# Attention: the cached-page units in halves, one a slot, and the copy of turned weights between the two lanes' sigmoids

## The edit

Each unit is worked as two halves, one a lane, in two slots of the pair: places 3, 4, 6, 7, 9, 10 in place of 2, 5, 8, and 2, 3, 4, 5, 6, 7, 9, 10 in place of 2, 5, 8, 10. A unit that stands at a step of the sampled sequences keeps both halves there. The semaphore counts halves. On ScalarE the copy of the turned weights stands between the sigmoids of lane 0 and those of lane 1.

```diff
-        for n, place in enumerate((2, 5, 8) if phase < 2 else (2, 5, 8, 10)):
-            units[own[place]] = at + n
+        for n, place in enumerate((3, 4, 6, 7, 9, 10) if phase < 2 else (2, 3, 4, 5, 6, 7, 9, 10)):
+            units[own[place]] = (at + n // LANES, n % LANES)
...
             def load_unit(u):
-                wait(sp, unit_used, u - 1)
+                wait(sp, half_used, LANES * (u - 1))
...
-            def gates_of(i):
+            def gates_of(i, e):
                 s = ATT[i]
-                if i >= 3:
+                if e == 0 and i >= 3:
                     act.wait_ge(turned, TURN["weights", i - 3] + 1)
-                if i >= 2:
+                if e == 0 and i >= 2:
                     act.wait_ge(a_done, LANES * (i - 1))
-                for e in range(LANES):
-                    z = lane_bank(i, e)[:, 0:s.width]
+                z = lane_bank(i, e)[:, 0:s.width]
...
             for slot in range(SLOTS):
                 if slot < NATT:
-                    gates_of(slot)
+                    gates_of(slot, 0)
                 for event in transposed_in(slot):
                     if event[0] != "outputs":
                         copy_turned(event)
...
+                if slot < NATT:
+                    gates_of(slot, 1)
                 i = attended(slot)
...
-            def page_scores(u):
+            def page_scores(u, e):
                 pe.wait_ge(page_in[u % 2], 16 * PAGES * (u // 2 + 1))
                 if b == 0:
-                    pe.wait_ge(ps_done, LANES * PART_STEP[group, half + 1] + LANES)
-                for e in range(LANES):
-                    for i in range(4):
-                        j = 4 * e + i
-                        last = mm(...)
-                last.then_inc(unit_used, 1)
+                    pe.wait_ge(ps_done, LANES * PART_STEP[group, half + 1] + e + 1)
+                for i in range(4):
+                    j = 4 * e + i
+                    last = mm(...)
+                last.then_inc(half_used, 1)
...
-                if slot in UNIT_AFTER:
-                    u = UNIT_AFTER[slot]
+                if slot in HALF_AFTER:
+                    u, e = HALF_AFTER[slot]
                     if u % 16 < 8:
-                        page_scores(u)
+                        page_scores(u, e)
                     else:
-                        page_values(u)
+                        page_values(u, e)
```

More of the change, by code:

```diff
@@ L110, in attention_steps @@
         at = 16 * group + (0, 4, 8, 12)[phase]
-        for n, place in enumerate((2, 5, 8) if phase < 2 else (2, 5, 8, 10)):
-            units[own[place]] = at + n
+        for n, place in enumerate((3, 4, 6, 7, 9, 10) if phase < 2 else (2, 3, 4, 5, 6, 7, 9, 10)):
+            units[own[place]] = (at + n // LANES, n % LANES)
     return steps, units
-ATT, UNIT_AFTER = attention_steps()
+ATT, HALF_AFTER = attention_steps()
 NATT = len(ATT)
@@ L123 @@
 PART_STEP = {(s.group, s.part): i for i, s in enumerate(ATT) if s.sample}
-LAST_UNIT = {u // 16: i for i, u in UNIT_AFTER.items() if u % 16 == 15}
+LAST_UNIT = {u // 16: i for i, (u, e) in HALF_AFTER.items() if u % 16 == 15 and e == LANES - 1}
 def transposed_in(slot):
@@ L339, in yoco_step @@
         page_in = [sem("page_in0"), sem("page_in1")]
-        unit_used = sem("unit_used")
+        half_used = sem("half_used")
         qblk_done = sem("qblk_done")
@@ L557, in _ @@
             load_slab(1)
-            sp.wait_ge(unit_used, UNITS)
+            sp.wait_ge(half_used, LANES * UNITS)
             for k in range(KT):
@@ L915, in _ @@
             act.wait_ge(qblk_done, 1)
-            def gates_of(i):
+            def gates_of(i, e):
                 s = ATT[i]
-                if i >= 3:
+                if e == 0 and i >= 3:
                     act.wait_ge(turned, TURN["weights", i - 3] + 1)
-                if i >= 2:
+                if e == 0 and i >= 2:
                     act.wait_ge(a_done, LANES * (i - 1))
-                for e in range(LANES):
-                    z = lane_bank(i, e)[:, 0:s.width]
[L926 to L929, removed]
-                    else:
[L931 to L938, removed]
+                z = lane_bank(i, e)[:, 0:s.width]
+                if not s.sample:
+                    act.wait_ge(z_done, LANES * ORDINAL[i] + e + 1)
+                    head = 2 * s.pair + e
+                    plus, minus = biasB[:, head:head + 1], nbias[:, head:head + 1]
+                else:
+                    if s.part == 2:
+                        act.wait_ge(new_scores, LANES * s.group + e + 1)
+                    else:
+                        act.wait_ge(half_used, LANES * (16 * s.group + (3 if s.part == 1 else 7)) + e + 1)
+                    plus, minus = sbias[:, e:e + 1], nsbias[:, e:e + 1]
+                nc.scalar.activation(remain(i)[:, e, CHUNK - s.width:CHUNK], z, ACT.Sigmoid, bias=minus, scale=-1.0)\
+                    .then_inc(s_ready, 1)
+                nc.scalar.activation(weights[:, i % 3, e, 0:s.width], z, ACT.Sigmoid, bias=plus).then_inc(ps_done, 1)
             def copy_turned(event):
@@ L987, in _ @@
                     group = ATT[slot - 1].pair // 4
-                    act.wait_ge(unit_used, 16 * (group + 1))
+                    act.wait_ge(half_used, LANES * 16 * (group + 1))
                     for e in range(LANES):
@@ L1435, in _ @@
                     if s.sample and s.part == 0 and s.group == 0:
-                        dve.wait_ge(unit_used, 8)
+                        dve.wait_ge(half_used, LANES * 8)
                         query_blocks(1)
@@ L1831, in page_scores, with page_values @@
                 if b == 0:
-                    pe.wait_ge(ps_done, LANES * PART_STEP[group, half + 1] + LANES)
-                for e in range(LANES):
-                    for i in range(4):
-                        j = 4 * e + i
-                        last = mm(bank[6 + e][32 * i:32 * i + 32, :], qblk[:, j, b, :],
-                                  pages[:, u % 2, :, j * P:(j + 1) * P], start=b == 0, stop=b == 3)
-                last.then_inc(unit_used, 1)
-            def page_values(u):
+                    pe.wait_ge(ps_done, LANES * PART_STEP[group, half + 1] + e + 1)
+                for i in range(4):
+                    j = 4 * e + i
+                    last = mm(bank[6 + e][32 * i:32 * i + 32, :], qblk[:, j, b, :],
+                              pages[:, u % 2, :, j * P:(j + 1) * P], start=b == 0, stop=b == 3)
+                last.then_inc(half_used, 1)
+            def page_values(u, e):
                 group, n = u // 16, u % 16 - 8
@@ L1845, in page_values @@
                 if n == 0:
-                    pe.wait_ge(ps_done, LANES * PART_STEP[group, 0] + LANES)
+                    pe.wait_ge(ps_done, LANES * PART_STEP[group, 0] + e + 1)
                     pe.wait_ge(copied, TURN["weights", PART_STEP[group, 0]] + 1)
[L1848 to L1860, removed]
+                for g in range(PAGES):
+                    for i in range(4):
+                        j = 4 * e + i
+                        last = mm(bank[6 + e][32 * i:32 * i + 32, b * P:(b + 1) * P],
+                                  sT[:, FULL * half + g, e, 32 * i:32 * i + 32],
+                                  pages[:, u % 2, g, j * P:(j + 1) * P], start=half == 0 and g == 0, stop=False)
+                if half == 1:
+                    for i in range(4):
+                        j = 4 * e + i
+                        last = mm(bank[6 + e][32 * i:32 * i + 32, b * P:(b + 1) * P],
+                                  nT[0:TS, e, 32 * i:32 * i + 32], vn[:, j * P:(j + 1) * P], start=False, stop=True)
+                last.then_inc(half_used, 1)
             def prompt_values(i):
@@ L1888, in _ @@
                 elif slot < NATT:
-                    page_scores(16 * ATT[slot].group + (3 if ATT[slot].part == 1 else 7))
+                    for e in range(LANES):
+                        page_scores(16 * ATT[slot].group + (3 if ATT[slot].part == 1 else 7), e)
                 for event in transposed_in(slot):
```

## The computation

```python
def sb_block(q, k, v, bias, q_pos, k_pos):
    z = jnp.einsum('bqhd,bkhd->bhqk', q, k) / math.sqrt(SB_HEAD_DIM)
    z = z + bias[None, :, None, None]
    mask = (k_pos[None, :] < q_pos[:, None])[None, None]
    log_1mb = jnp.where(mask, jax.nn.log_sigmoid(-z), 0.0)
    tail = lax.cumsum(log_1mb, axis=3, reverse=True) - log_1mb
    log_a = jnp.where(mask, jax.nn.log_sigmoid(z) + tail, -jnp.inf)
    a = jnp.exp(log_a)
    return jnp.einsum('bhqk,bkhd->bqhd', a, v)
```

## Baseline

| what | before |
|---|---|
| median of 3 runs | 3426.22 us (3425.96 to 3435.81) |
| the profiled execution | 3428.07 us, span 3426.3 us |
| TensorE busy | 3167.6 us, 92% of the span |
| VectorE busy | 1773.7 us, 52% |
| ScalarE busy | 740.3 us, 22% |
| slices 23 to 28 of 40 (85.7 us each), TensorE busy, tenths | 8 8 8 8 9 8 |
| the same slices, VectorE busy, tenths | 3 1 8 8 7 8 |

### Its profile

One profiled execution on the slowest core, in us unless ns is written; L12 is line 12 of the kernel. 1 busy time (PEld: TensorE's weight loads), 2 busy tenths in 40 slices (PEclk: granted clock), 3 DMA queues, 4 the chain that ended last, 5 costly groups with the idle time before them and its releaser, 6 DMA issues. The chain is left out here.

```text
span 3426.3 us, 59942 instructions
## 1 busy us (share of the span) xinstructions
PE 3167.6 (92%) x24506; PEld 2991.7 (87%) x24506; DVE 1773.7 (52%) x2568; ACT 740.3 (22%) x1267; POOL 998.0 (29%) x642
## 2 busy tenths in 40 slices
PE   6999999979999999998899888878999999999985
PEld 6888888869999999998899845556999999999985
DVE  4665656575444444456613188786254344434565
ACT  3111111122000000021301076665030000000221
POOL 5122221212332323224322323232233232323232
PEclk9999999989999999999999999999999999999997
DMA  3111111101111111112222555454111111111112
GB/s 101 45 45 45 39 51 39 45 26 44 43 49 43 48 44 45 46 56 61 66 96 87 198 182 194 174 207 177 43 44 48 44 46 45 44 48 43 57 54 75
DMA packets 72526, 247.52 MB, mean 72 GB/s; under 512 B 11058, under 2 KB 15154, under 8 KB 71986
## 3 DMA queue, kind: packets, MB, share of 16 engines
q1 hardware_dynamic: 64594, 221.15, 20.0%
q10 hardware_dynamic: 7776, 24.11, 1.9%
HBM read 218.88 MB, written 26.35 MB: 72 GB/s over the span
## 5 line engine op out<-in xcount | busy, mean ns | idle before, releaser
L1487 PE MATMUL psum<-xh,wh 128*128 128x352 f32 x4032 | 1328.0, 329 | 59.9 <-POOL wl L602 45.2
L1491 PE MATMUL psum<-xl,wh 128*128 128x352 f32 x4032 | 1303.8, 323 | 0.0
L1492 PE MATMUL psum<-xh,wl 128*128 128x352 f32 x4032 | 1302.6, 323 | 0.0
L600 POOL CAST wh<-raw 128x1024 fp32r<-128x1024 f32 x236 | 258.7, 1096 | 2029.3 <-PE psum L1487 1065.0
L1487 PEld LDWEIGHTS psum<-xh,wh 128*128 128x128 f32 x4032 | 766.1, 190 | 82.4 <-issue 57.8
L1491 PEld LDWEIGHTS psum<-xl,wh 128*128 128x128 f32 x4032 | 767.8, 190 | 2.1
L1492 PEld LDWEIGHTS psum<-xh,wl 128*128 128x128 f32 x4032 | 765.0, 190 | 0.0
L602 POOL TENSOR_TENSOR wl<-raw,wh 128x1024 fp32r<-128x1024 f32 x236 | 593.4, 2514 | 18.9
L1035 DVE TENSOR_TENSOR h<-h,psum 128x352 f32<-128x352 f32 x672 | 346.9, 520 | 343.2 <-PE psum L1492 343.0
L1487 PE MATMUL psum<-ah,wh 128*128 128x352 f32 x1344 | 446.7, 332 | 51.8 <-DVE h L1035 23.2
L1491 PE MATMUL psum<-al,wh 128*128 128x352 f32 x1344 | 441.5, 328 | 0.0
(11 more groups left out here) (181 smaller groups left out, 2696.6 us busy)
## 6 DMA issues: line engine op xcount, KB each, us to landing
raw<-in_wstream SPq DMA_DIRECT2D x236, 512.0 KB, 3.6
h<-in_kT_cache SPq DMA_DIRECT2D x64, 512.0 KB, 5.0
h<-in_v_cache SPq DMA_DIRECT2D x64, 512.0 KB, 4.9
h<-in_xT SPq DMA_DIRECT2D x3, 1408.0 KB, 11.3
out_kT_out<-work ACTq DMA_DIRECT2D x8, 528.0 KB, 2.7
out_vT_out<-work ACTq DMA_DIRECT2D x8, 528.0 KB, 2.7
qT_scratch<-work ACTq DMA_DIRECT2D x8, 528.0 KB, 2.8
h_scratch<-h SPq DMA_DIRECT2D x1, 4224.0 KB, 14.4
```

Of the source, the lines that this page charges most:

```text
L600: nc.gpsimd.tensor_copy(wh[:, slot, :], raw[:, slot, :]).then_inc(split_hi, 1)
L1487: ins = mm(out, wh[:, slot, ws], mh, start=first, stop=False)
L1491: mm(out, wh[:, slot, ws], ml, start=False, stop=False)
L1492: return mm(out, wl[:, slot, ws], mh, start=False, stop=last)
```

## Measured

The kernel now needs 1.1% less time.

The changed kernel takes 3393.40 us in the median of 4 runs (3389.56 to 3397.02), beside 3429.79 us for the kernel before in 4 runs (3425.96 to 3435.81). The ratio is 0.9894, with a 95% interval of 0.9878 to 0.9910: about 36 us, or 1.1%, faster. The two profiled executions, 3428.07 us for the kernel before and 3397.02 us for the changed one, differ by 31 us.

The account below looks back on a forecast made before the run. It took no engine to fill the attention, the three taking turns, with VectorE's 334 us plus hand-overs as floor. 32 us closed less 17 us paid nets 15: 3426 - 15 gives 3411 us, 3389 to 3431 in 8 of 10 cases.

Parts of the forecast that it names:

- The engines take turns in the attention, and what is won there reaches the end in full: In the attention, about 410 us, no engine fills the span (TensorE busy 336 us, VectorE 334); gains there reach the end.
- The early copy closes most of TensorE's waits for it: TensorE waits 44.9 us in 47 places for turned weights; the copy comes 1.4 us earlier, so most should close.
- A unit of 1.96 us falls into halves, so each lump is more often hidden: Page units in the attention: halves of about 1 us in two slots, each lump more often hidden.
- Half of VectorE's 63.5 us of waits for a sigmoid closes, 32 us: VectorE waits 63.5 us in 41 places for ScalarE's first sigmoid; half of it, 32 us, was to close.
- At 16 of the 41 places VectorE pays for the copy between the lanes, 1.04 us each, 17 us: Lane 1's first sigmoid comes one copy, 1.04 us, later; VectorE waits between its scans at 16 places, 17 us lost.
- The sum: VectorE's waits in the attention: 32 us closed less 17 us paid, net gain 15 us, 3426 to 3411 us.
- The bound that more than 35 us was unlikely: In the attention the floor is VectorE's 334 us plus small hand-overs, so a gain over 35 us is unlikely.
- The page loads, with less time to come in, cost little: Page loads have less time between one unit's end and the start of the unit after next in its buffer; little expected.
- The way to the other side: All 41 places pay a copy, 43 us, only 32 us return: about 11 us slower, 3437 us; slower by over 0.3%: 0.14.

## Afterwards

### Why the prediction held, and which of its steps did not

**The main cause.** The gain comes from where in the pair the page units stand. In the kernel before they followed places 2, 5, 8 (and 10); with whole units moved to 4, 7, 10 (3, 5, 7, 10 in the pairs with four) and nothing else changed, the kernel took 3394.67 us (3427.70 before, in the same set of runs), a ratio of 0.9896 (0.9864 to 0.9927), where the full change has 0.9894 (0.9878 to 0.9910). The copy between the sigmoids is a second way to part of the same gain: alone it has 0.9925 (3403.96 us). With both, units whole, it is 0.9882 (3389.66 us). The two gains, 33 and 27 us, overlap: together they make about 41 us, not 60. Dividing the units added nothing measurable there: whole units at the late places with the early copy were no slower than the change.

Why a place matters can be read in one pair. Places 0 to 2 are narrow steps (128, 256 and 384 keys), on which VectorE spends little, so it has nothing queued when step 3, the first of 512 keys, is due. Before, a values unit of 1.96 us stands on TensorE from 2126.07 to 2128.03 us, right ahead of the scores of step 3, which is the last line here (start us, us, engine, line, and in brackets the idle time before and what ended it):

```profile
2125.57 1.91 DVE L1425 TENSOR_TENSOR_SCAN work<-work 128x384 f32<-128x384 f32 x2 [0.74 <-ACT work L936]
...
2127.56 0.96 DVE L1430 TENSOR_TENSOR work<-work 128x768 f32<-128x768 f32 x1
...
2127.96 0.50 PE L1805 MATMUL psum<-wh,ah 64*128 64x512 f32 x2
```

VectorE is done with step 2 at 2128.52 (2127.56 + 0.96); ScalarE gets the scores of step 3 at 2129.20, after 1.71 us idle, and VectorE starts step 3 at 2129.93, after 1.41 us. With the units moved and nothing else, the same pair has the scores of step 3 first, and the unit behind them, while VectorE is on steps 2 and 3:

```profile
2106.06 1.90 DVE L1425 TENSOR_TENSOR_SCAN work<-work 128x384 f32<-128x384 f32 x2 [0.76 <-ACT work L935]
...
2106.57 0.50 PE L1805 MATMUL psum<-wh,ah 64*128 64x512 f32 x2
...
2108.05 0.96 DVE L1430 TENSOR_TENSOR work<-work 128x768 f32<-128x768 f32 x1
...
2108.72 1.96 PE L1850 MATMUL psum<-h,work 128*32 128x128 f32 x64
...
2108.92 3.03 DVE L1425 TENSOR_TENSOR_SCAN work<-work 128x512 f32<-128x512 f32 x2
```

The unit costs the same 1.96 us, and the scans of step 3 do not wait. Over the eight pairs VectorE's idle time ahead of step 3 went from 12.7 us to 0.0, ahead of step 9 from 9.3 to 0.0, and ahead of step 7 from 15.7 to 7.7.

**The engines take turns in the attention, and what is won there reaches the end in full.** Right. The attention, first to last scan, went from 403.4 to 375.6 us, 27.8 of the 31 us between the two profiled executions.

**The early copy closes most of TensorE's waits for it.** Right as a mechanism: 44.9 us before, 9.2 after, 8.3 with the copy alone. Part of that wait needed no early copy: it fell to 29.2 us where only the units had moved.

**A unit of 1.96 us falls into halves, so each lump is more often hidden.** This step failed. The diff also changed the places, and the prediction gave that no term; it put the gain on the size of the lump and on the copy. It was the place, and the copy. The halves at the new places with the copy left late took 3407.03 us (0.9931, 0.9907 to 0.9956), about 12 us more than whole units at the late places (3394.67 us), as medians of two sets of runs; in the two traces the attention is 7.6 us longer (384.6 and 377.0 us). The trace of the halves shows where: at step 7 VectorE idles 21.6 us in the eight pairs, against 7.7. Slot 6 also has the turning of the next pair's values (eight transposes and one more copy), and every pair of the halves has one in slot 6, right ahead of the scores of step 7, where no whole late unit stands. That this is the reason was not tried by itself, and TensorE's granted clock was also a little lower in that attention, 0.93 in the mean against 0.94.

**Half of VectorE's 63.5 us of waits for a sigmoid closes, 32 us.** This is the term of the sum that was mis-sized. The 63.5 us hold 6.0 us ahead of the very first scan, which the changed kernel has too. Of the rest, the idle time ahead of lane 0's scan went from 57.8 to 11.6 us, 46 us, four fifths of it.

**At 16 of the 41 places VectorE pays for the copy between the lanes, 1.04 us each, 17 us.** The sum was right and the meaning was not. Idle time between the lanes' scans is 16.7 us in the changed kernel (0.7 before), at 23 places of 0.7 us in the mean. But with the copy placed one sigmoid later it is 0.1 us and the time is the same, 3394.53 us (0.9884, 0.9851 to 0.9917): the wait moved ahead of lane 0's scan (11.6 to 21.8 us) and ahead of the multiplication (11.4 us). It was no price on the path that could be had back alone.

**The sum.** 46.2 - 16.0 = 30.2 us of VectorE's idle time ahead of its scans went, and some 3 us elsewhere. VectorE's busy time between the first scan and the last rose by 5.3 us (331.3 to 336.6), so the attention got 27.8 us shorter. The prediction's net 15 us was half of that. It had 3411 us; the measured 3393.40 us lies inside its range of 3389 to 3431 us, near the low end, and the side was right. That it lies inside is owed to the width of the range: the mechanism that was given a price, smaller lumps, is not the one that paid, and the gain of 36 us is over twice the 15. The bound that more than 35 us was unlikely did not hold either, as whole late units with the early copy gained 41 us; VectorE's busy time was no near floor, for it was still idle 39 of 375.6 us. The runs of the kernel before spread from 3419.58 to 3441.82 us over all sets, so the 5 us between 31 (profiled) and 36 (medians) are within that spread.

**The page loads, with less time to come in, cost little.** Right in size; the waits are there. TensorE waits 5.7 us in 4 places for pages, and none before. In the pairs with four units it has three slots between the end of a unit (3) and the start of the unit after next (6). With the early copy and whole late units there are four (3 to 7), with the halves begun at the old places five (3 to 8), and in both no wait for pages shows. In the fourth pair of the changed kernel a half of a values unit waits 2.19 us, the scores of step 7 come late behind it, and ScalarE and VectorE idle 5.21 and 2.70 us:

```profile
2133.77 1.76 PE L1851 MATMUL psum<-h,work 128*32 128x128 f32 x32 [2.19 <-DMA h<-in_v_cache]
...
2137.23 0.69 ACT L935 ACTIVATE work<-psum,work 128x512 f32<-128x512 f32 x1 [5.21 <-PE psum L1806]
...
2137.95 1.28 DVE L1426 TENSOR_TENSOR_SCAN work<-work 128x512 f32<-128x512 f32 x1 [2.70 <-ACT work L935]
```

**The way to the other side**, in which all 41 places pay a copy and the time ends at 3437 us, did not come about. Even where the copy alone was moved, the idle time between the lanes was 26.9 us, and the kernel still gained 27 us, because the idle time ahead of lane 0 fell from 57.8 to 11.6 us.

What stays open: the places alone were tried as one set, so the shares of the single moves (2 to 4 or 3, 5 to 7, 8 to 10 or 7) come from VectorE's idle times ahead of each step and not from runs; and whether dividing helps at the old places for its smaller lump or because half of the work comes later was not told apart.

### What to carry to other kernels

Where side work is put into slots of a pipeline whose steps differ in width, ask which engine has work queued at that slot: a lump of 2 us behind three narrow steps stalled VectorE in seven of eight pairs, and the same lump one or two slots later, behind the scores of a wide step, left no wait there. A diff that both divides and moves work has two causes, and each wants its own term in the sum. Two changes that close the same idle time don't add (33 and 27 us made 41 us here), and a wait that appears in the new trace isn't a price until taking it away moves the time.

### What the runs showed of the hardware

Around the 2.19 us wait for pages shown above TensorE was busy only 1.47 of 4.00 us, and then it ran at a lower granted clock for a while; its score matmuls of 512 columns took 0.79, 0.63 and 0.63 us a pair instead of 0.50, 0.39 and 0.40 us, and its half of a values unit 1.76 us instead of 1.08. Windows of the changed kernel around it:

```profile
core 0: us, PE busy (x) PEld busy (x) DVE busy (x) ACT busy (x) POOL busy (x), PEclk, DMA share, GB/s
2129.00:2133.00 4.00, 1.47 (x19) 1.06 (x18) 3.91 (x4) 2.48 (x6) 0.84 (x2) 1.00 0.99 386
2133.00:2137.50 4.50, 3.73 (x41) 2.60 (x42) 2.13 (x4) 0.27 (x1) 0.72 (x1) 0.62 0.91 372
2137.50:2142.00 4.50, 4.50 (x72) 3.41 (x70) 3.17 (x3) 4.38 (x8) 0.00 (x0) 1.00 0.13 38
```

The granted clock is 1.00 of 2.4 GHz, then 0.62 in the mean, which is most of the stretch at the lower level of 1.2 GHz, then 1.00 again: time in which TensorE has little to do costs a second time in the matmuls behind it. The Trainium skill, "TensorE: Matmul & The Clock Gate", section "What's actually happening", has a monitor of TensorE's activity halve its clock after idling; the trace agrees. It takes no wait for pages, though. In the same pair of the kernel before, without one, TensorE was busy 1.59 of 4.00 us while it waited 2.40 us for the multiplication, and the granted clock was 0.57 in the 4 us behind:

```profile
2134.00:2138.00 4.00, 1.59 (x16) 1.02 (x14) 3.91 (x3) 1.29 (x3) 3.92 (x2) 1.00 0.73 232
2138.00:2142.00 4.00, 4.00 (x69) 2.79 (x72) 3.88 (x6) 2.22 (x4) 2.22 (x3) 0.57 0.94 337
```

Over the attention the mean granted clock is 0.95 before and after, so the clock doesn't explain the gain.

The first of the windows of the changed kernel shows the 16 DMA engines 99% busy at 386 GB/s while TensorE waited, though the attention's mean is 203 GB/s: the pages come in bursts.

VectorE's scans are not of one length. In the kernel before two scans of 512 elements took 4.96 us at 2129.93, where 2.46 us is usual, and GpSimd's splits ran beside them:

```profile
2129.53 1.04 POOL L659 CAST wh<-raw 128x1024 fp32r<-128x1024 f32 x1
...
2130.65 3.15 POOL L661 TENSOR_TENSOR wl<-raw,wh 128x1024 fp32r<-128x1024 f32 x1
```

Nor is that pair alone. Of the 104 scans of 512 elements there, the 90 beside which GpSimd worked no more than 0.1 us took 1.20 to 1.29 us each; the ten that overlap the subtraction of line 661 took up to 3.38 us, 1.99 in the median. Scans beside GpSimd's casts alone, two here and 12 in the changed kernel, stayed at 1.20 to 1.23 us. The Trainium skill, "SBUF — State Buffer", section "SBUF: two separate sides", says that VectorE and GpSimd share a port pair that one of them holds for a whole instruction, VectorE with two inputs in SBUF among the cases. The long scans beside GpSimd's subtraction agree with it. Beside the casts it is not the scan that lost time, and no run here took GpSimd's work away to show the cause.
